# Hybrid decoder trunk: nine units of each odd expert batch beside the ring in place of four

## The diff under test

Odd batches keep nine units beside the ring: places 0 to 5 (gate and up of three experts) in the arena, and places 8, 9 and 10 (three down units) in `side_down`, `h_transposed` and `o_transposed`. The room comes from the normalised rows, which are no longer kept, from the transposed input of the router, which now shares a buffer with the transposed attention output, and from the bias and mask tables, which now lie inside the arena. Tokens are gathered from the residual rows, and the one-hot matrix carries each row's reciprocal root mean square. Chunks of batch 0 are used in the order 6, 7, 0 to 5 of their places. The loads for batch 1 are issued in three steps as buffers become free: four at the first out-projection unit used, four when the attention output is complete, one when the router's product is done; the first loads behind the start go to places 6 and 7. The order of the loads of batch 2 is places 0 to 5, then (after the last one of batch 1) 8, 9, 10, 6, 7, 11.

```diff
-SIDE = (0, 1, 2 * GROUPS, 2 * GROUPS + 1)
-OTHERS = tuple(i for i in range(BATCH) if i not in SIDE)
+SIDE = (0, 1, 2, 3, 4, 5, 2 * GROUPS, 2 * GROUPS + 1, 2 * GROUPS + 2)
+CHUNK_PLACE = (6, 7, 0, 1, 2, 3, 4, 5)
...
-        xn = sb("x_normed", [P, NT, D])
+        oT = sb("o_transposed", [P, KD, S])
         hT = sb("h_transposed", [P, KD, S])
-
-        oT = xn[:].rearrange("p t d -> p (t d)").rearrange("p (k s) -> p k s", k=KD)
         ident = sb("ident", [P, P])
...
-        btab = sb("bias", [P, 8, SC], BF16)
-        smask = sb("strict_mask", [P, SC], BF16)
-        sreset = sb("scan_reset", [P, SC], BF16)
-
-        side_down = [sb("side_down", [P, UNIT])[:], hT[:].rearrange("p k s -> p (k s)")]
-
-
-        ARENA = 16450
+        side_down = [sb("side_down", [P, UNIT])[:]] + [v[:].rearrange("p k s -> p (k s)") for v in (hT, oT)]
+
+
+        ARENA = 18400
         arena = sb("arena", [P, ARENA])
...
+        junk_m = carve(D)
+        xg = junk_m
+        xT = oT
+        xt = carve(KD, P)
...
+        def pair_of_places(a):
+            return arena[:, a:a + 2 * UNIT].rearrange("p (u w) -> p u w", u=2)
+        beside_at = at[0]
+        tables_at, side_at = beside_at + 3 * UNIT, beside_at + 4 * UNIT
+        side_pairs = [pair_of_places(side_at), pair_of_places(beside_at), pair_of_places(beside_at + 2 * UNIT)]
+
+        half_words = arena[:, tables_at:tables_at + UNIT].bitcast(BF16)
+        btab = half_words[:, 0:8 * SC].rearrange("p (h c) -> p h c", h=8)
+        smask = half_words[:, 8 * SC:9 * SC]
+        sreset = half_words[:, 9 * SC:10 * SC]
+
+
+        at[0] = 0
         kept_qT = carve(4, S)
...
-            def load_chunk(l, k):
-
-                dst = ring[:, slot_of(U_MOE[l] + k), :].rearrange("p (g c n) -> p g c n", g=GROUPS, c=2)
+            def load_chunk(l, i):
+
+                k = CHUNK_PLACE.index(i)
+                dst = ring[:, slot_of(U_MOE[l] + i), :].rearrange("p (g c n) -> p g c n", g=GROUPS, c=2)
                 for c, w in enumerate((moe_w_gate, moe_w_up)):
                     src = w[l, 0:GROUPS].rearrange("e (p k) n -> p k e n", k=KD)[:, k]
-                    sp.dma_start(dst[:, :, c, :], src).then_inc(moe_landed[l][k], 16)
+                    sp.dma_start(dst[:, :, c, :], src).then_inc(moe_landed[l][i], 16)
 
             def part(i):
 
@@ -580,7 +587,7 @@
 
                 c = part(i)[1]
                 if odd and i in SIDE:
-                    dst, there = side_down[part(i)[0]] if c == 2 else side_pair[:, i, :], side_landed[l][i]
+                    dst, there = side_down[part(i)[0]] if c == 2 else side_pairs[part(i)[0]][:, part(i)[1], :], side_landed[l][i]
                 else:
                     dst, there = ring[:, slot_of(U_MOE[l] + i), :], moe_landed[l][i]
                 dst = dst.rearrange("p (a b) -> p a b", a=KF if c == 2 else KD)
@@ -598,25 +605,50 @@
 
             def moe_units(l):
 
-                beside = False
+                def second(i):
+                    load_expert(l, i, 1, GROUPS + part(i)[0])
+
+                early, late = False, False
                 for i in range(BATCH):
                     free, count = released(U_MOE[l] + i - RING)
-                    if free is wo_used and not beside:
+                    if free is wo_used and not early:
 
                         sp.wait_ge(wo_used, OUT_UNITS * l + 1)
-                        for j in SIDE:
-                            load_expert(l, j, 1, GROUPS + part(j)[0])
-                        beside = True
+                        for j in (0, 1, 8, 9):
+                            second(j)
+                        early = True
+                    if free is wo_used and count == OUT_UNITS * (l + 1):
+
+                        sp.wait_ge(o_ready, 4 * (l + 1))
+                        for j in (2, 3, 4, 5):
+                            second(j)
+                        late = True
                     sp.wait_ge(free, count)
                     if i < KD:
                         load_chunk(l, i)
                     else:
                         load_expert(l, i, 0, part(i)[0])
-                for i in OTHERS:
-                    sp.wait_ge(*((y_full[l], 1) if part(i)[1] == 2 else
-                                 (chunk_used[l], i + 1) if i < KD - 1 else (gu_full[l], 1)))
-                    load_expert(l, i, 1, GROUPS + part(i)[0])
-                with sp.Fori(1, OWN // 2) as p:
+                assert early and late
+
+                sp.wait_ge(rt_full, 2 * l + 1)
+                second(10)
+
+
+                def chunk_of_place(i):
+                    k = CHUNK_PLACE.index(i)
+                    sp.wait_ge(*((chunk_used[l], k + 1) if k < KD - 1 else (gu_full[l], 1)))
+
+                for i in (6, 7):
+                    chunk_of_place(i)
+                    second(i)
+                for i in range(6):
+                    chunk_of_place(i)
+                    load_expert(l, i, 0, 2 * GROUPS + part(i)[0])
+                sp.wait_ge(y_full[l], 1)
+                second(11)
+                batch_units(l, 2, 0, own(2), (8, 9, 10, 6, 7, 11))
+                batch_units(l, 3, 1, own(3))
+                with sp.Fori(2, OWN // 2) as p:
                     for odd in range(2):
                         batch_units(l, p * 2 + odd, odd, own(p * 2 + odd))
...
-                            last = T.matmul(bank[2 + hf][:], oneh[:, t, :], xn[:, t, hf * 512:(hf + 1) * 512],
+                            last = T.matmul(bank[2 + hf][:], oneh[:, t, :], xs[:, t, hf * 512:(hf + 1) * 512],
                                             start=(t == 0), stop=(t == NT - 1))
...
                         if first:
-                            there(k, p, odd)
+                            there(CHUNK_PLACE[k], p, odd)
                         for g in range(GROUPS):
                             if k == 0 and not first:
                                 there(2 * g, p, odd)
                                 there(2 * g + 1, p, odd)
                             s = slot_of(U_MOE[l] + 2 * g)
-                            w = side_pair if odd and g == 0 else ring[:, s:s + 2, :]
+                            w = side_pairs[g] if odd and 2 * g in SIDE else ring[:, s:s + 2, :]
                             w = w.rearrange("p u (k c) -> p u k c", k=KD)[:, :, k, :]
                             if first:
-                                w = ring[:, slot_of(U_MOE[l] + k), :].rearrange("p (g c) -> p g c", g=GROUPS)[:, g, :]
+                                w = ring[:, slot_of(U_MOE[l] + CHUNK_PLACE[k]), :].rearrange("p (g c) -> p g c", g=GROUPS)[:, g, :]
...
-                pe.wait_ge(xn_ready, NT * (l + 1))
                 gather(0)
...
                 n36 = NG + NE
                 dve.wait_ge(rt_full, 2 * l + 1)
+                dve.wait_ge(rstd_ready, 2 * l + 2)
                 v = bank[0][:, 0:NT * 64].rearrange("p (t c) -> p t c", t=NT)[:, :, 0:n36]
...
-                normed(2 * l + 1)
...
-                        last = V.scalar_tensor_tensor(out=oneh[:, t, :], in0=iota_s[:], scalar=r_q[:, 0, t:t + 1],
-                                                      in1=ctmp[:, t, :], op0=ALU.is_equal, op1=ALU.add)
+                        ch.count(V.scalar_tensor_tensor(out=ctmp[:, t, :], in0=iota_s[:], scalar=r_q[:, 0, t:t + 1],
+                                                        in1=ctmp[:, t, :], op0=ALU.is_equal, op1=ALU.add))
+                    ch.wait()
+                    for t in range(NT):
+                        last = V.tensor_scalar(oneh[:, t, :], ctmp[:, t, :], rstd[:, t:t + 1], None, ALU.mult)
                     last.then_inc(b_ready[l], 1)
```

More of the change, by code:

```diff
@@ L274, in carve @@
             return a
+        junk_m = carve(D)
+        xg = junk_m
+        xT = oT
+        xt = carve(KD, P)
+        oneh = carve(NT, P)
+        comb = carve(NT, P)
+        ctmp = carve(NT, P)
+        otmp_m = carve(NT, P)
+        combT = carve(NT, P)
+        en = carve(FF)
+        hid = carve(FF)
+        hidT = carve(KF, P)
+        yb = carve(D)
+        halves_m = hidT.rearrange("p k q -> p (k q)")
+        lg = carve(NT, NG + NE)
+        r_gm, r_i, r_pg, r_ws, r_m1, r_m2, r_s = (carve(NT) for _ in range(7))
+        r_q, p_q, places = (carve(2, NT) for _ in range(3))
+        ge, g_eq, g_oh = (carve(NT, NG) for _ in range(3))
+        we, e_eq, oh1, oh2 = (carve(NT, EG) for _ in range(4))
+        mask, wtmp, qe, over = (carve(NT, NE) for _ in range(4))
+        f12 = carve(2, NT, NE)
+        tov, vin, vex, dq = (carve(NE) for _ in range(4))
+        cmp7 = carve(NE, S // TILE - 1)
+        ov = [a.rearrange("p (j e) -> p j e", j=MAXOVER) for a in (yb[:, 0:512], yb[:, 512:], xg[:, 0:512])]
+        ovr = carve(MAXOVER)
+        nb_f = carve(2)
+        nb_s = carve(1)
+        def pair_of_places(a):
[8 more added lines that the diff above has]
+        at[0] = 0
         kept_qT = carve(4, S)
@@ L320, in program @@
         gates = carve(NT, 8, 3)
```

(12 more changed lines are left out.)

## The computation

```python
def hier_moe(x, norm_g, w_grp, b_grp, w_exp, b_exp, w_gate, w_up, w_down):
    h = rms_norm(x, norm_g).reshape(-1, D_MODEL)
    ...                              # top-1 group of 4, top-2 of its 8 experts, weights comb
    def step(acc, params):
        wg, wu, wd, c = params       # (1024, 256), (1024, 256), (256, 1024), (256 tokens,)
        y = (jax.nn.silu(h @ wg) * (h @ wu)) @ wd
        return acc + c[:, None].astype(y.dtype) * y, None
    acc, _ = lax.scan(step, jnp.zeros_like(h), (w_gate, w_up, w_down, comb.T))   # 32 experts
    return x + acc.reshape(shp)
```

## Where the time went without the edit

| what | value |
|---|---|
| time, median of 3 (lowest to highest) | 799.99 us (796.23 to 802.38) |
| profiled execution, its own time | 802.63 us |
| its span | 800.6 us |
| TensorE busy | 684.7 us, 86% |
| VectorE / ScalarE / GpSimd busy | 247.1 / 163.8 / 116.8 us |
| moved by DMA, mean rate | 234.84 MB, 293 GB/s |
| rate in the slices of the expert layers | 418 to 424 GB/s |
| chain that ended last | PE 57%, DMA 27%, DVE 6%, SPq 4%, ACT 3% |

### Its profile

One profiled execution on the slowest core, in us unless ns is written; L12 is line 12 of the kernel. 1 busy time (PEld: TensorE's weight loads), 2 busy tenths in 40 slices (PEclk: granted clock), 3 DMA queues, 4 the chain that ended last, 5 costly groups with the idle time before them and its releaser, 6 DMA issues.

```text
span 800.6 us, 9799 instructions
## 1 busy us (share of the span) xinstructions
PE 684.7 (86%) x3555; PEld 350.2 (44%) x3555; DVE 247.1 (31%) x709; ACT 163.8 (20%) x451; POOL 116.8 (15%) x187
## 2 busy tenths in 40 slices
PE   7999988699779769779899997987799778778787
PEld 5887534333223223233788874543333223223222
DVE  0234552563023023022222554434543113113103
ACT  3234552011011011010322443432011101101100
POOL 8000120222022012010810000000222102202200
PEclk9999999899898999899999998999799899889899
DMA  8989374079999999999994333612099999999992
GB/s 263 289 199 293 104 295 151 8 307 390 423 423 418 424 421 422 420 421 321 349 262 141 106 106 105 253 63 106 1 400 391 420 423 421 422 421 422 418 423 87
DMA packets 77862, 234.84 MB, mean 293 GB/s; under 512 B 15872, under 2 KB 52736, under 8 KB 55296
## 3 DMA queue, kind: packets, MB, share of 16 engines
q1 hardware_dynamic: 77824, 234.32, 76.6%
HBM read 233.25 MB, written 1.05 MB: 293 GB/s over the span
## 4 chain that ended last, share of the span: by engine, by line
PE 57%; DMA 27%; DVE 6%; SPq 4%; ACT 3%; issue 2%; POOL 0%; DVEq 0%; ACTq 0%
DMA ring<-in_moe_w_up_dram 26%; PE bank L868 18%; PE bank L1115 18%; PE bank L1006 6%; SPq L587 4%; PE bank L1071 2%; PE bank L1163 2%; PE bank L1155 2%; PE bank L815 2%; PE bank L912 2%; DMA ring<-in_ev_w_in_dram 1%; PE bank L903 1%; PE bank L932 1%; PE bank L900 1%; PE bank L827 1%
## 5 line engine op out<-in xcount | busy, mean ns | idle before, releaser
L1115 PE MATMUL bank<-ring,arena 128*32 128x512 f32 x896 | 163.1, 705 | 55.6 <-DMA ring<-in_moe_w_up_dram 54.8
L868 PE MATMUL bank<-ring,h_transposed 128*128 128x256 f32 x640 | 143.6, 384 | 1.6 <-DMA ring<-in_ev_w_in_dram 1.6
L868 PEld LDWEIGHTS bank<-ring,h_transposed 128*128 128x128 f32 x640 | 121.6, 192 | 20.9 <-issue 5.2
L1115 PEld LDWEIGHTS bank<-ring,arena 128*32 128x32 f32 x896 | 41.6, 127 | 167.5 <-issue 166.4
L1769 DVE TENSOR_SCALAR arena<-arena 128x256 f32<-128x256 f32 x16 | 4.7, 297 | 274.8 <-ACT arena L1394 274.8
L1115 PE MATMUL bank<-arena 128*32 128x512 f32 x128 | 69.4, 694 | 0.0
L1163 PE MATMUL bank<-arena 128*128 128x512 f32 x128 | 59.2, 606 | 11.3 <-ACT arena L1402 11.3
L1006 PE MATMUL bank<-ring,x_normed 128*128 128x512 f32 x128 | 61.8, 631 | 3.5 <-DVE x_normed L1537 2.9
L1071 PE MATMUL bank<-x_normed,arena 128*128 128x512 f32 x128 | 61.4, 625 | 2.3 <-DVE arena L1750 2.3
L1394 ACT ACTIVATE arena<-bank 128x256 f32<-128x256 f32 x16 | 6.1, 383 | 278.5 <-PE bank L1115 278.5
L1155 PE MATMUL bank<-ring,arena 128*32 128x512 f32 x384 | 58.1, 596 | 0.0
(11 more groups left out here) (226 smaller groups left out, 739.5 us busy)
## 6 DMA issues: line engine op xcount, KB each, us to landing
ring<-in_moe_w_down_dram SPq DMA_DIRECT2D x48, 1024.0 KB, 18.9
ring<-in_moe_w_gate_dram SPq DMA_DIRECT2D x48, 1024.0 KB, 11.6
ring<-in_moe_w_up_dram SPq DMA_DIRECT2D x48, 1024.0 KB, 13.6
ring<-in_od_w_in_dram SPq DMA_DIRECT2D x11, 1024.0 KB, 12.0
ring<-in_ev_w_in_dram SPq DMA_DIRECT2D x9, 1024.0 KB, 11.6
ring<-in_moe_w_gate_dram SPq DMA_DIRECT2D x16, 512.0 KB, 4.0
ring<-in_moe_w_up_dram SPq DMA_DIRECT2D x16, 512.0 KB, 5.4
arena<-in_moe_w_gate_dram SPq DMA_DIRECT2D x8, 1024.0 KB, 22.1
```

Of the source, the lines that this page charges most:

```text
L868: last = T.matmul(bank[units[0] % 2][:, t * UC:(t + 1) * UC], hT[:, k, t * P:(t + 1) * P], w[:, k, :], start=(k == 0), stop=(k == KD - 1))
L1115: last = T.matmul(bank[0][g * TILE:(g + 1) * TILE, :], xt[:, k, g * TILE:(g + 1) * TILE], w, start=(k == 0), stop=(k == KD - 1))
```

## Timing with the edit

New time over old: 0.962, so faster.

The changed kernel takes 767.07 us (median of 4, 764.62 to 774.71) beside 798.11 us of the kernel before (793.77 to 802.38). The ratio is 0.962, 95% interval 0.954 to 0.970: 31 us less. The forecast was 771 us, in the range 763 to 784. The profiled execution took 774.71 us, with a span of 773.0 us and a mean granted clock of 0.942; the others had 0.952 to 0.959.

What follows compares the result with a forecast made beforehand. The weight stream was taken to bound the two mixture-of-experts layers. Terms of 12.5, 1.8 and 0.9 us gave 15.2 us a layer, about 30 us in both: 770 us, then 771 after one us for small gaps; range 763 to 784.

Steps and rivals of the forecast that it cites:

- a way to a slower kernel: Odd batches, three ring places: load queue stands at last down place, some 3 us dry in fourteen batches, about 812 us; 0.02.
- Five units, 12.5 us a layer: Before each expert layer's first batch: five more units load in idle time, so last gate and up units land 12.5 us earlier.
- such gaps: Odd batches, where the last ring place is still awaited in order: small gaps, one us taken off the gain.
- The earlier restart of the queue, 1.8 us a layer: Behind batch 0's start: chunks 0 and 1 free ring places at once, bringing the stream's restart forward by about 1.8 us.
- Normalising the rows less, 0.9 us a layer: Routing chain: VectorE's 1.42 us of normalising leaves; two small scalings and a hand-over take back an estimated 0.5 us.
- TensorE can follow the shorter stream: Expert layers: TensorE has 9 us to spare in each of six batches, so it keeps up with the shorter stream.
- the 17.50 us: Before the last gate and up product at 359.18 us: read as the last batch's wait for its units, 17.50 us.

## Afterwards

### Why the prediction was right, and where it had sizes and a reason wrong

**The main cause.** The expert layers are bound by the transfer of weights, and five 1.05 MB units a layer more are loaded while the transfers would idle, before the layer's first batch. With these five units loaded only after the first batch had started, and everything else of the change kept, the kernel took 792.4 us, where the changed kernel takes 767.1 and the kernel before, timed beside this one, 802.2. Two of them late gave 774.5 us. Between the first batch's start and the last gate and up product lie 198.0 us before and 182.5 after in each layer, and 194 with the five units late: of these 15.4 us the five units are 11.5. This mechanism is the one that was forecast, with 12.5 us.

**The second condition, which the prediction had only as a way to a slower kernel.** It said that the load queue, which keeps its order, might stand at the last down place until the batch before is finished and let the transfers run dry for 3 us in each of fourteen batches, 812 us. The mechanism is real but sits elsewhere. TensorE uses up a batch in 20.7 us where the transfers need 30, so the stock of 21 units shrinks and is gone by batch 3. Only as long as it lasts do the transfers need places that are free a batch early. With all units still loaded ahead, but places 2 to 5 and 10 made to wait for the batch before from batch 2 on, the kernel took 790.7 us: 11.2 of the 15.4 us a layer gone, in 12 us of idle transfers between 190 and 220 us. The same waits from batch 4 on cost under 1 us a layer (768.7 us), in batch 3 alone they cost 4 us a layer (777.6 us). So the early units and the early release in batches 2 and 3 need each other. Either one with the earlier restart of the queue, worth 1.7 us, shortens a layer's stretch from first batch to last gate and up product by some 4 us; both together do so by 15.4.

**Five units, 12.5 us a layer.** Measured 11.5: 2.3 us a unit and not 2.5, as the transfers now dip to 402 GB/s in two of the stretches behind the start, from 190 to 210 us, while TensorE still works off its stock. That is 0.9 us unused. The load queue of the changed kernel there (start us, us):

```profile
190.15 0.43 SPq L594 DMA_DIRECT2D ring<-in_moe_w_up_dram  x1
198.98 0.33 SPq L594 DMA_DIRECT2D ring<-in_moe_w_down_dram  x1
```

For over 8 us it stands at the last down place of batch 2 (place 11). The 14 units issued since 163.15 us need some 35 us, an estimate from 2.49 us each, and so run out at about the time when the queue goes on. The forecast allowed 1 us for such gaps in the whole kernel; this is 0.9 us in one layer. That the wait makes the dip is argued from these rows, and no run took it away.

**The earlier restart of the queue, 1.8 us a layer.** The restart came 1.73 us earlier, counted from the start of batch 0. But with its five units late the change still shortens a layer's stretch from first batch to last gate and up product by 4.0 us, from 198.0 to 194.0, since a dip of the kernel before is gone as well. That dip, in the kernel before (the last number is GB/s):

```profile
190.00:200.00 10.00, 8.84 (x53) 3.88 (x52) 6.04 (x12) 2.65 (x6) 4.19 (x6) 1.00 0.95 368
```

Here 1.3 us of the transfers went unused: the queue stood still until 190 us, when batch 1's gate and up product was done. In layer two the stretch from 600 to 610 us has 361 GB/s, 1.4 us unused. So the restart was sized right, the dip was a term that the forecast put at nothing, and about 1 us of the 4.0 is not accounted for; part of it can be scatter: with the gather from the residual rows alone put into the kernel before, and the loads as they were, layer two's stretch was 196.4 us in place of 198.0. The sum came close partly by luck: a layer was forecast at 12.5, 1.8 and 0.9 us, 15.2 in all, and the terms came out at 11.5, 4.0 and (as follows) 0.2. The first and third were taken too large by 1.7 us together, the second too small by 2.2.

**Normalising the rows less, 0.9 us a layer.** The durations are as said, 1.42 us gone and 0.58 us of scaling added with a hand-over of 0.04, but the 1.42 us did not all stand in the chain. Half of it ran while TensorE added up the halves of the router's product, for which the routing waits in any case. That product and the first routing operation behind it, before and then after (start us, us):

```profile
141.75 0.60 PE L854 MATMUL bank<-fold_halves,arena 128*128 128x36 f32 x4 [0.68 <-DVE arena L1447]
143.08 0.42 DVE L1660 SCALAR_TENSOR_TENSOR arena<-bank,rstd,router_b 128x36 f32<-128x36 f32 x2
...
144.23 0.61 PE L886 MATMUL bank<-fold_halves,arena 128*128 128x36 f32 x4 [0.68 <-DVE arena L1473]
144.88 0.42 DVE L1687 SCALAR_TENSOR_TENSOR arena<-bank,rstd,router_b 128x36 f32<-128x36 f32 x2 [0.80 <-PE bank L886]
```

From the one to the other it is 1.33 us before and 0.65 after: 0.7 us saved and not 1.4. From the last one-hot operation that both kernels have to the gather it is 0.77 us before (152.99 to 153.76) and 1.29 after (154.86 to 156.15): 0.5 us added. That leaves 0.2 us a layer, with the same differences in layer two. Nor did batch 0 start earlier in layer one: measured from the last step of the residual add it started 28.0 us on (27.4 before), and 28.5 in layer two (28.6 before). The granted clock of TensorE moves this by more than the change does. The same sixteen router products and eight gather products of the changed kernel, in layer one and layer two (start us, us, what):

```profile
139.91 3.65 PE bank L877 x16
...
156.15 3.71 PE bank L1103 x8
...
540.39 1.94 PE bank L877 x16
...
554.85 6.59 PE bank L1103 x8
```

The router products take 1.94 us with a granted clock of 1.00, 2.4 GHz, and 3.65 with 0.50, 1.2 GHz; over the gather products it is 1.00 in layer one and 0.56 in layer two. Each start of an expert layer has gaps in TensorE's work, and the low stretch falls on the router products in one layer and on the gather in the other. The Trainium skill, "TensorE: Matmul & The Clock Gate", Part 1, says that the clock has just these two states, and that the same kernel comes out with a different number of products at the lower one from run to run. The traces agree: 3.65 for 1.94 us in one kernel, and the gather of layer two took 6.59 us here and 3.71 in each of the three kernels with later waits, whose code on this stretch is the same. A gain of 0.2 us on this chain lies under that scatter. With the gather from the residual rows alone put into the kernel before, the ratio was 0.995 (0.991 to 0.999), 797.6 us beside 802.2.

**TensorE can follow the shorter stream.** Right. From batch 3 on the chain goes through the transfers of up units again, 14 to 22 us at a time. These are times from issue to landing, and so are the 17.50 us that the forecast read as a wait before the last product: TensorE itself stood idle for an up unit 4.0 us at most in both kernels, 54.8 us in all before and 42.4 (40.1 and 2.3) after. From 200 to 340 us the transfers ran at 420 GB/s:

```profile
200.00:340.00 140.00, 117.36 (x637) 41.51 (x638) 30.98 (x63) 13.82 (x30) 20.80 (x30) 0.93 1.01 420
```

The Trainium skill, "DMA: Bandwidth & Descriptors", section Bandwidth, gives 425 GB/s for a load of 16 MB by one core alone; the trace agrees, with 420. So a unit less behind the start is worth nearly its full transfer time, 2.1 to 2.3 us of 2.49.

### What to carry to other kernels

Where a stage is bound by transfers and an idle stretch lies ahead of it, every buffer that is dead by then is worth its bytes over the rate, here 2.3 us a MiB. Check two things: that the loads are issued in the idle stretch, and that the queue behind them never stands at a place of which the data isn't used up, until the stock is gone. Here one down unit that waited too long in batch 2 and the places of batch 3 that did so cost 11.2 us a layer together, about as much as the five units bring; the first alone is about 7 us, by difference. After that the waits may be tight.

### What was not expected of the hardware

Eight identical gather products took 3.71 us in one layer and 6.59 in the other. The three kernels with later waits have the same code as the changed kernel on the stretch ahead of batch 0; in layer two the way from the last step of the residual add to batch 0 took 25.6 to 25.7 us in each of their profiles and 28.5 in that of the changed kernel. Gains of about 1 us on a stretch with gaps in TensorE's work can't be read from one trace.
